# Small loads, position bias and gate bias moved to later places in SyncE's queue of a two-layer block kernel

## The chip, the cores and the metric

The kernel runs on one core of one Trainium2 chip. The metric is the device time of one execution in microseconds; of the kernel before there are three runs, 875.44, 871.27 and 868.7 us, with a median of 871.27 us. All inputs and outputs are 32-bit floats, the sequence has 256 tokens (two tiles of 128) and the model width is 1024.

## The reference

Two transformer layers follow each other. Only the first is touched by the change, and of it the first third:

```python
h = rmsnorm(x, pre_mix_w[l])
proj = h @ w_in[l]                 # q_a k_a | v_a q_b | k_b v_b | gate_a | gate_b
gates = jax.nn.sigmoid(proj[..., o0:] + b_gate[l])
lam = jnp.exp(jnp.sum(lq1 * lk1)) - jnp.exp(jnp.sum(lq2 * lk2)) + lambda_init
y_a = diff_attention(q_a, k_a, v_a, lam, subln_w[l], lambda_init)
y_b = neighbourhood_attention_2d(q_b, k_b, v_b, rpb[l])
merged = g_a * (y_a @ w_branch_a[l]) + g_b * (y_b @ w_branch_b[l])
x = x + rmsnorm(merged @ w_out[l], post_mix_w[l])
```

`diff_attention` (four heads with two maps each, a penalty on the distance between tokens) needs `lam` and `subln_w`. `neighbourhood_attention_2d` (eight heads) adds a position bias from `rpb`, masked outside a window of 16 columns. The second layer turns part of its queries and keys by sines and cosines of `positions_2`; those tables are made early, together with `lam`.

## The kernel before, in words

The weights of all matrix products are cut into 257 units of 128 rows by up to 1024 columns, numbered from 0 in the order in which they are used: units 0 to 7 belong to `qk_a`, 8 to 15 to `v_a_q_b`, 16 to 23 to `k_b_v_b`, 24 to 31 to `gate_a`. A unit goes through a ring of nine slots (`RING`). SyncE (SP) issues two loads of 256 KB for it (`weights`, L452), after waiting until TensorE (PE) is done with the unit nine before it. ScalarE (ACT) rounds the unit to a high part (L523), VectorE (DVE) subtracts that from the raw values for a low part (L1020, two inputs in SBUF), and PE multiplies both token tiles with it, six matmuls of 512 columns for each tile (L805). The first tile is called t0, the second t1.

All engines work in order through one list of steps, made by `timeline()`. ACT and DVE make units ready in advance: before each matmul step they first prepare all units up to six beyond those used so far. Work of the attention is put between the products of a group: `setup` (the sines, `lam`, the distance table; on DVE L1335 to L1368, on ACT two function tables and three short activations) stands inside `qk_a` for t1, the turns of queries and keys inside `v_a_q_b`, the eight steps of the first attention inside `k_b_v_b`. When a product is finished, its accumulator is copied away: for `v_a_q_b` ACT copies the half q_b (L552) and DVE the half v_a (L1059), in the order of the list. `k_b_v_b` uses the same accumulators, so PE's first matmul of unit 16 waits for both copies of t0, and that for t1 for those of t1.

SP's queue is one list, too: x, a gain, units 0 to 8, then another gain, four rows of lambda, `subln_w`, the positions and sixteen loads of position bias (L476, each for half the partitions and one head, six rows of 64 values per partition), then the units from 9 on. After unit 20 come four loads of gate bias into the same tile `gates` in which the position bias was delivered, behind a wait for GpSimd (POOL). POOL makes the masked bias `minus_bias` from the position bias, in one pass over it (L1470) and four selecting passes (L1476, L1479), and after it a few dozen short mask operations; its next task is the norm of the first attention (L1397).

Of the kernel before, what the change touches and what calls it, by code (L numbers as in the profile page):

```python
# [29 lines left out]
P = 128  # L30
SEQ = 256
TOKS = SEQ // P
# [8 lines left out]
DA_HEADS, NA_HEADS, HD = 4, 8, 64  # L41
# [7 lines left out]
RING = 9  # L49
# [39 lines left out]
def timeline(last=None):  # L89
# [5 lines left out]
    def do(*step):  # L95
        return ("do",) + step
# [53 lines left out]
    out.append(do("norm_turn", "mix", 0))  # L150
    out.append(do("first_norm", 1))
    whole("qk_a", 0, do("norm_turn", "mix", 1), 3)
    whole("qk_a", 1, do("setup"), 1)
    mm("v_a_q_b", 2, [[do("qk_a_turn", 0)], [do("qk_a_turn", 1)]], 1, 4)
    q = [[] for _ in range(24)]
    q[0].append(do("q_b_turn", 0))
    q[1].append(do("q_b_turn", 1))
# [75 lines left out]
def program(nc, known, last, ins, out):  # L233
# [6 lines left out]
    with ctx:  # L240
# [190 lines left out]
        def _(sp):  # L431
# [5 lines left out]
            def bc(ap, n=P):  # L437

                return ap.to_broadcast([n, ap.shape[-1]]) if ap.shape[0] == 1 else ap
# [17 lines left out]
            load_x(1)  # L457
            for u in range(1, RING):
                weights(u)
            sp.dma_start(gain[:, 1, :], bc(dram["post_mix_w"])).then_inc(*tick("gain1", "out", 16))  # L460
            for n, name in enumerate(("lambda_q1", "lambda_k1", "lambda_q2", "lambda_k2")):
                load_small(lam_in[:, n, :], bc(dram[name]), name)
            load_small(sub_w[:, :], bc(dram["subln_w"]), "subln_w")
            for t in range(TOKS):
                load_small(pos_i[:, t:t + 1], dram["positions_2"][:, t * P:(t + 1) * P].rearrange("a p -> p a"),
                           "positions")


            flat = gates1.rearrange("p g t d -> p (g t d)")
            for r in range(2):  # L470
                for h in range(NA_HEADS):
                    src = bass.AP(tensor=dram["rpb"].tensor,
                                  offset=h * RPB_HEAD + (5 - r) * RPB_ROW + NA_COLS - 1 - (GRID - 1),
                                  ap=[[1, GRID], [RPB_ROW, 6], [1, GRID]])
                    dst = flat[r * GRID:(r + 1) * GRID, h * 6 * GRID:(h + 1) * 6 * GRID]
                    sp.dma_start(dst.rearrange("p (t j) -> p t j", t=6), src)\  # L476
                        .then_inc(*tick("bias_loaded", (r, h), 16))
            for u in range(RING, n_units):
                weights(u)
                if u == FIRST["gate_b"] + 4:  # L480

                    sp.wait_ge(*at("scored", ("da", 7)))
                    for t in range(TOKS):
                        sp.dma_start(x[:, t, :], dram["x"][0, t * P:(t + 1) * P, :])\
                            .then_inc(*tick("x_again", None, 16))
                if u == FIRST["up0"] + 4 and last != 1:

                    sp.wait_ge(*at("merged", ("merged", 1)))
                    for key, dst, src in (("cq", cq_w, bc(dram["mla_norm_cq_2"])),
                                          ("ckv", ckv_w, bc(dram["mla_norm_ckv_2"])),  # L490
                                          ("gln", gln_w, bc(dram["gla_norm_2"])),
                                          ("gb", gb_w, bc(dram["gla_b_gate_2"])),
                                          ("gate2", wg2, dram["gla_w_gate2_2"][0])):
                        sp.dma_start(dst[:, :], src).then_inc(*tick("small2_loaded", None, 16))
                if u == 20:

                    sp.wait_ge(*at("pool", "bias_masked"))
                    for g in range(2):
                        for t in range(TOKS):
                            sp.dma_start(gates1[:, g, t, :], bc(dram["b_gate"][:, g * D:(g + 1) * D]))\  # L500
                                .then_inc(*tick("gate_bias", None, 16))
            for t in range(TOKS):
                if last == 1:
                    sp.wait_ge(*at("residual", ("down", t)))
                    src = x[:, t, :]
                else:
                    sp.wait_ge(*at("normed", ("final", t)))
                    src = row[:, t, :]
                sp.dma_start(out[0, t * P:(t + 1) * P, :], src).then_inc(*tick("stored", t, 16))
# [501 lines left out]
        def _(dve):  # L1011
# [320 lines left out]
            def setup():  # L1332

                for i in range(16):
                    m = nc.vector.memset(inv[:, i:i + 1], 1.0 / (10000.0 ** (i / 16)))  # L1335
                for n in range(4):
                    m = nc.vector.memset(stat("q_scale", 4)[:, n:n + 1], -HD ** -0.5 * 4.0 ** (n + 1))
                then(m)
                dve.wait_ge(*at("small_loaded", "positions"))
                then(nc.vector.tensor_copy(pos_f[:, :], pos_i[:, :]))  # L1340
# [26 lines left out]
                then(nc.vector.tensor_tensor(lam[:, 2:3], lam[:, 0:1], lam[:, 1:2], ALU.subtract))  # L1367
                signal(nc.vector.tensor_scalar(lam[:, 2:3], lam[:, 2:3], 0.8 - 0.6, None, ALU.add), "vec", "lambda", True)  # L1368

            for i, st in enumerate(steps):  # L1370
                if st[0] == "mm":
                    advance(ahead_of(i))
                elif st[0] == "take":
                    take(*st[1:])
                elif st[0] == "ahead":
                    advance(st[1])
                else:
                    step(*st[1:])
# [180 lines left out]
```

## Time and profile before

| what | value |
|---|---|
| median of three runs | 871.27 us (868.7 to 875.44) |
| span of the profiled execution, first to last instruction | 869.5 us |
| time around that span | not listed; the median of the runs lies 1.8 us above the span |
| PE busy | 801.1 us (92% of the span) |
| DVE busy | 490.7 us (56%) |
| ACT busy | 380.8 us (44%) |
| POOL busy | 85.7 us (10%) |
| PE's mean granted clock | 0.971 of full speed |

The profile is of one execution. A line of a timeline gives the start, the time to the end of the last of a run of equal instructions, the engine, the line, the operation, the tiles, their shapes and count, and in brackets the idle time in front of it with what ended it. An instruction that has to share something with another engine shows as a longer one, not as idle time.

### The profile page before, as it was taken

What the parts mean: (1) busy time and instruction counts of PE and PEld (TensorE: products, weight loads), DVE (VectorE), ACT (ScalarE), POOL (GpSimd) and SP (SyncE); (2) the same over time, 40 slices, a digit from 0 to 9 for tenths busy, and PEclk for the clock granted to TensorE, in tenths of its full rate; (3) what the DMA queues carried; (4) which work ended last, traced back from release to release, by engine and by line L of the source; (5) the groups of instructions that cost most, each with busy time, mean ns of one, the idle gap of its engine ahead of it and who ended that gap; (6) DMA issues with size and microseconds to landing.
All of it is one profiled execution on the core that took longest, in us unless ns stands there. A gap on an engine that the chain in (4) does not pass through costs nothing. (4 is left out here: it accounts for less than half of the span.)

```text
span 869.5 us, 10395 instructions
## 1 busy us (share of the span) xinstructions
PE 801.1 (92%) x4032; PEld 659.8 (76%) x4032; DVE 490.7 (56%) x671; ACT 380.8 (44%) x571; POOL 85.7 (10%) x125
## 2 busy tenths in 40 slices
PE   7899898899989999899988996799799999999996
PEld 6687776778778888878877875678677888888785
DVE  4496754366756555564456537744376665555642
ACT  4455644543444443353344453345334444434431
POOL 3194000000100000000112123220000000000000
PEclk8999999999999999999989997799999999999999
DMA  9876343235656553565454742223235455536731
GB/s 324 199 236 243 97 137 106 97 121 170 196 194 202 182 178 127 181 229 176 135 176 129 223 135 74 79 92 122 70 123 194 145 191 183 184 118 196 233 132 48
DMA packets 84528, 138.60 MB, mean 159 GB/s; under 512 B 16880, under 2 KB 24448, under 8 KB 84480
## 3 DMA queue, kind: packets, MB, share of 16 engines
q1 hardware_dynamic: 83760, 135.32, 48.4%
q10 hardware_dynamic: 720, 2.62, 0.9%
q8 instruction: 32, 0.52, 0.2%
q14 instruction: 16, 0.13, 0.0%
HBM read 136.86 MB, written 1.05 MB: 159 GB/s over the span
## 5 line engine op out<-in xcount | busy, mean ns | idle before, releaser
L1020 DVE TENSOR_TENSOR weights_low<-weights_raw,weights_high 128x1024 fp32r<-128x1024 f32 (+4 forms) x257 | 305.4, 1217 | 143.3 <-ACT weights_high L523 141.4
L523 ACT ACTIVATE weights_high<-weights_raw 128x1024 fp32r<-128x1024 f32 (+4 forms) x257 | 248.9, 1002 | 101.4 <-DMA weights_raw<-in_w_in_dram 25.9
L805 PE MATMUL acc<-weights_high,h_high 128*128 128x512 f32 (+4 forms) x768 | 238.8, 393 | 25.7 <-DVE weights_low L1020 14.2
L805 PE MATMUL acc<-weights_low,h_high 128*128 128x512 f32 (+4 forms) x768 | 230.1, 381 | 0.0
L805 PE MATMUL acc<-weights_high,h_low 128*128 128x512 f32 (+4 forms) x768 | 228.6, 379 | 0.0
L805 PEld LDWEIGHTS acc<-weights_high,h_high 128*128 128x128 f32 x768 | 136.3, 192 | 56.0 <-DVE weights_low L1020 18.0
L805 PEld LDWEIGHTS acc<-weights_low,h_high 128*128 128x128 f32 x768 | 142.8, 192 | 27.4
L805 PEld LDWEIGHTS acc<-weights_high,h_low 128*128 128x128 f32 x768 | 142.3, 191 | 27.6
L1397 POOL TENSOR_SCALAR stats<-stats 128x1 f32<-128x1 f32 (+1 forms) x22 | 5.7, 259 | 671.5 <-ACT row L535 612.5
L805 PE MATMUL acc<-weights_high,y_high 128*128 128x512 f32 (+1 forms) x148 | 49.7, 418 | 2.5 <-DVE gates L1067 1.3
L805 PE MATMUL acc<-weights_low,y_high 128*128 128x512 f32 (+1 forms) x148 | 47.8, 406 | 0.0
L805 PE MATMUL acc<-weights_high,y_low 128*128 128x512 f32 (+1 forms) x148 | 47.2, 401 | 0.0
L654 ACT ACTIVATE probs<-probs,stats 128x256 f32<-128x256 f32 (+1 forms) x48 | 23.1, 483 | 49.6 <-DVE stats L1201 49.6
L569 ACT ACTIVATE silu_tmp<-acc 128x512 f32<-128x512 f32 (+1 forms) x24 | 13.4, 560 | 63.7 <-PE acc L805 63.7
L1102 DVE SCALAR_TENSOR_TENSOR silu_tmp<-silu_tmp,acc 128x512 f32<-128x512 f32 (+1 forms) x24 | 15.4, 643 | 43.3 <-ACT silu_tmp L569 43.3
L1038 DVE SCALAR_TENSOR_TENSOR y_low<-aux,y_high 128x512 fp32r<-128x512 f32 (+1 forms) x20 | 12.8, 650 | 41.8 <-ACT y_high L530 41.8
L805 PE MATMUL acc<-weights_high,f_high 128*128 128x512 f32 x112 | 35.3, 396 | 0.0
L805 PE MATMUL acc<-weights_high,f_low 128*128 128x512 f32 x112 | 35.2, 395 | 0.0
L805 PE MATMUL acc<-weights_low,f_high 128*128 128x512 f32 x112 | 35.2, 395 | 0.0
L805 PEld LDWEIGHTS acc<-weights_low,y_high 128*128 128x128 f32 x148 | 29.6, 201 | 6.0
L805 PEld LDWEIGHTS acc<-weights_high,y_low 128*128 128x128 f32 x148 | 29.5, 200 | 6.0
L805 PEld LDWEIGHTS acc<-weights_high,y_high 128*128 128x128 f32 x148 | 27.3, 198 | 8.6 <-DVE weights_low L1020 2.3
(207 smaller groups left out, 663.2 us busy)
## 6 DMA issues: line engine op xcount, KB each, us to landing
weights_raw<-in_w_in_dram SPq DMA_DIRECT2D x136, 256.0 KB, 4.1
weights_raw<-in_w_down_dram SPq DMA_DIRECT2D x44, 256.0 KB, 4.0
weights_raw<-in_ffn_w_down_dram SPq DMA_DIRECT2D x44, 256.0 KB, 3.9
weights_raw<-in_w_gate_dram SPq DMA_DIRECT2D x40, 256.0 KB, 3.6
weights_raw<-in_w_up_dram SPq DMA_DIRECT2D x40, 256.0 KB, 4.3
weights_raw<-in_ffn_w_gate_dram SPq DMA_DIRECT2D x40, 256.0 KB, 3.6
weights_raw<-in_ffn_w_up_dram SPq DMA_DIRECT2D x40, 256.0 KB, 4.3
weights_raw<-in_w_out_dram SPq DMA_DIRECT2D x32, 256.0 KB, 3.3
```

Source lines behind the costliest of these rows:

```text
L523: nc.scalar.activation(hi[:, u % RING, 0:w], raw[:, u % RING, 0:w], ACT.Copy)\
L569: nc.scalar.activation(fe[:, t, 0:w], a0[:, 0:w], ACT.Tanh, scale=0.5)\
L654: j = nc.scalar.activation(T[:, i % 2, hb * 256:hb * 256 + n], T[:, i % 2, hb * 256:hb * 256 + n], ACT.Exp, scale=-1.0, bias=stat(("min", ...
L805: i = nc.tensor.matmul(acc[:, 2 * t + b, 0:width], lhs[:, k0, sl], w[:, u % RING, d:d + width], start=(kt == 0 and n == 0), stop=(kt == kt ...
L1020: nc.vector.tensor_tensor(lo[:, u % RING, 0:w], raw[:, u % RING, 0:w], hi[:, u % RING, 0:w].bitcast(F32), ALU.subtract)\
L1038: nc.vector.scalar_tensor_tensor(dst[1][:, kt0:kt0 + n, s], aux[bank][:, 0:n * P].rearrange("p (k s) -> p k s", k=n), scale, dst[0][:, kt0 ...
L1102: then(nc.vector.scalar_tensor_tensor(e, e, 1.0, a0[:, 0:w], ALU.add, ALU.mult))
L1397: then(g.tensor_scalar(ms, stat(("ss", key), width), 1.0 / n, EPS, ALU.mult, ALU.add))
```

## The change

In SP's list the second gain, lambda, `subln_w`, positions and the position bias leave their place in front of unit 9. Lambda and `subln_w` are issued after unit 10, the positions after unit 11, and the position bias in pairs (both halves of one head) after each of the units 12 to 19. The gate bias, with its wait for POOL, moves from behind unit 20 to behind unit 30, and the second gain goes behind it. In the list of steps `setup` moves from the second product of `qk_a` into `v_a_q_b`, behind its tenth step, and four memsets of scale factors leave `setup` for the start of DVE's list.

```diff
     whole("qk_a", 0, do("norm_turn", "mix", 1), 3)
-    whole("qk_a", 1, do("setup"), 1)
-    mm("v_a_q_b", 2, [[do("qk_a_turn", 0)], [do("qk_a_turn", 1)]], 1, 4)
+    whole("qk_a", 1)
+    mm("v_a_q_b", 2, [[do("qk_a_turn", 0)], [do("qk_a_turn", 1)], [do("setup")]], 1, 4)
...
-            sp.dma_start(gain[:, 1, :], bc(dram["post_mix_w"])).then_inc(*tick("gain1", "out", 16))
-            for n, name in enumerate(("lambda_q1", "lambda_k1", "lambda_q2", "lambda_k2")):
-                load_small(lam_in[:, n, :], bc(dram[name]), name)
-            load_small(sub_w[:, :], bc(dram["subln_w"]), "subln_w")
-            for t in range(TOKS):
-                load_small(pos_i[:, t:t + 1], dram["positions_2"][:, t * P:(t + 1) * P].rearrange("a p -> p a"),
-                           "positions")
...
             for u in range(RING, n_units):
                 weights(u)
+                if u == RING + 1:
+                    for n, name in enumerate(("lambda_q1", "lambda_k1", "lambda_q2", "lambda_k2")):
+                        load_small(lam_in[:, n, :], bc(dram[name]), name)
+                    load_small(sub_w[:, :], bc(dram["subln_w"]), "subln_w")
+                if u == RING + 2:
+                    for t in range(TOKS):
+                        load_small(pos_i[:, t:t + 1], dram["positions_2"][:, t * P:(t + 1) * P]
+                                   .rearrange("a p -> p a"), "positions")
+                if RING + 3 <= u < RING + 3 + NA_HEADS:
+                    for r in range(2):
+                        load_bias(r, u - RING - 3)
...
-                if u == 20:
+                if u == 30:
 
                     sp.wait_ge(*at("pool", "bias_masked"))
                     for g in range(2):
                         for t in range(TOKS):
                             sp.dma_start(gates1[:, g, t, :], bc(dram["b_gate"][:, g * D:(g + 1) * D]))\
                                 .then_inc(*tick("gate_bias", None, 16))
+                    sp.dma_start(gain[:, 1, :], bc(dram["post_mix_w"])).then_inc(*tick("gain1", "out", 16))
```

SP's queue of the kernel before, from unit 1 to unit 20 and the gate bias behind it (two loads a unit):

```order
L452 DMA weights_raw<-in_w_in_dram 128x512 x16
L460 DMA gain<-in_post_mix_w_dram 128x1024
L442 DMA lambda_in<-in_lambda_q_dram 128x64
...
L442 DMA subln_bc<-in_subln_w_dram 128x128
L442 DMA positions<-in_positions_dram 128x1 x2
L476 DMA gates<-in_rpb_dram 64x6x64 x16
L452 DMA weights_raw<-in_w_in_dram 128x512 x24
L500 DMA gates<-in_b_gate_dram 128x1024 x4
```

The same stretch of SP's queue with the change:

```order
L452 DMA weights_raw<-in_w_in_dram 128x512 x20
L442 DMA lambda_in<-in_lambda_q_dram 128x64
...
L442 DMA subln_bc<-in_subln_w_dram 128x128
L452 DMA weights_raw<-in_w_in_dram 128x512 x2
L442 DMA positions<-in_positions_dram 128x1 x2
L452 DMA weights_raw<-in_w_in_dram 128x512 x2
L468 DMA gates<-in_rpb_dram 64x6x64 x2
...
L452 DMA weights_raw<-in_w_in_dram 128x512 x22
L504 DMA gates<-in_b_gate_dram 128x1024 x4
L506 DMA gain<-in_post_mix_w_dram 128x1024
```

Units 9 and 10 now stand directly behind unit 8. Unit 11 has five small loads in front of it, unit 12 the two of the positions, and each of the units 13 to 20 one pair of the position bias. Unit 17 has five pairs ahead of it, the last pair stands behind unit 19.

DVE's list before, from the low parts of units 6 to 8 to the first copy of v_a (the rows of `setup` are those from `inverse_period` to `lambda`):

```order
L1020 TENSOR_TENSOR weights_low<-weights_raw,weights_high 128x1024 x3
L1335 MEMSET inverse_period 128x1 x16
...
L1368 TENSOR_SCALAR lambda<-lambda 128x1
L1020 TENSOR_TENSOR weights_low<-weights_raw,weights_high 128x1024 x5
L1172 TENSOR_TENSOR q_a_T<-aux,stats 64x4x128 x2
L1020 TENSOR_TENSOR weights_low<-weights_raw,weights_high 128x1024 x2
...
L1020 TENSOR_TENSOR weights_low<-weights_raw,weights_high 128x1024 x4
L1059 COPY v_a<-acc 128x512
```

The same stretch with the change:

```order
L1025 TENSOR_TENSOR weights_low<-weights_raw,weights_high 128x1024 x8
L1177 TENSOR_TENSOR q_a_T<-aux,stats 64x4x128 x2
...
L1025 TENSOR_TENSOR weights_low<-weights_raw,weights_high 128x1024 x2
L1340 MEMSET inverse_period 128x1 x16
...
L1371 TENSOR_SCALAR lambda<-lambda 128x1
L1025 TENSOR_TENSOR weights_low<-weights_raw,weights_high 128x1024 x2
L1064 COPY v_a<-acc 128x512
```

`setup` stood between the low parts of units 8 and 9. Now it stands between those of units 17 and 18, and only the low parts of units 18 and 19 are between it and the copy of v_a. On ACT it stands between the high parts of the same units.

## Rows read from the trace of the kernel before

**Rows 1.** Stretches: length, busy time of each engine, PE's clock, DMA share, GB/s.

```profile
40.00:50.00 10.00, 6.81 (x27) 5.32 (x26) 7.52 (x3) 7.85 (x9) 9.44 (x4) 0.83 0.89 330
70.00:80.00 10.00, 10.00 (x49) 8.40 (x50) 4.84 (x14) 6.45 (x15) 5.04 (x16) 1.00 0.66 231
```

**Rows 2.** Timeline of PE: units 8, 9, a turn, and unit 16's first.

```profile
39.30 0.62 PE L805 MATMUL acc<-weights_high,h_high 128*128 128x512 f32 x2
...
40.21 0.61 PE L805 MATMUL acc<-weights_high,h_low 128*128 128x512 f32 x2
44.01 1.14 PE L805 MATMUL acc<-weights_high,h_high 128*128 128x512 f32 x2 [3.19 <-DVE weights_low L1020]
...
46.66 1.47 PE L775 MATMUL aux<-ident,row 128*128 128x128 f32 x8
...
68.15 0.70 PE L805 MATMUL acc<-weights_high,h_high 128*128 128x512 f32 x2
```

**Rows 3.** Timeline of ACT: high parts of units 9 and 10, copy of `qk_a` t1.

```profile
41.32 1.06 ACT L523 ACTIVATE weights_high<-weights_raw 128x1024 fp32r<-128x1024 f32 x1 [7.97 <-DMA weights_raw<-in_w_in_dram]
42.63 1.06 ACT L523 ACTIVATE weights_high<-weights_raw 128x1024 fp32r<-128x1024 f32 x1 [0.25 <-DMA weights_raw<-in_w_in_dram]
...
46.28 1.00 ACT L547 ACTIVATE row<-acc 128x1024 f32<-128x1024 f32 x1
```

**Rows 4.** Timeline of SP: small loads, position bias, the units behind them.

```profile
11.81 0.55 SPq L442 DMA_DIRECT2D lambda_in<-in_lambda_q_dram  x1
...
15.45 1.15 SPq L442 DMA_DIRECT2D positions<-in_positions_dram  x2
16.64 16.68 SPq L476 DMA_DIRECT2D gates<-in_rpb_dram  x16
33.36 24.69 SPq L452 DMA_DIRECT2D weights_raw<-in_w_in_dram  x24
```

**Rows 5.** Line L476, loads issued between 16 and 18 us: ns of issue, landing.

```profile
L476 SPq DMA_DIRECT2D gates<-in_rpb_dram x2: 747/938/1130, 16.6 to 17.4; - x2
DMA to landing us min/median/max: 6.6/6.6/6.6
```

**Rows 6.** Line L476, the last two loads (issued at 32.0 and 32.7 us).

```profile
DMA to landing us min/median/max: 4.6/5.9/7.3
```

**Rows 7.** Line L452 between 74 and 80 us: weights with nothing ahead.

```profile
DMA to landing us min/median/max: 2.6/2.7/2.9
```

**Rows 8.** Timeline of DVE: first and last of `setup`, copy of v_a, first score.

```profile
28.65 0.23 DVE L1335 MEMSET inverse_period<- 128x1 f32 x16 [0.87 <-PE acc L805]
...
33.58 0.15 DVE L1368 TENSOR_SCALAR lambda<-lambda 128x1 f32<-128x1 f32 x1
...
67.35 0.69 DVE L1059 COPY v_a<-acc 128x512 f32<-128x512 f32 x1
...
74.09 0.42 DVE L1201 CUSTOM_DVE_ANT_0 probs<-aux,distance 128x256 f32<-128x256 f32 x1
```

**Rows 9.** Timeline of POOL: first bias pass, last of four selecting passes, what follows.

```profile
40.13 2.76 POOL L1470 TENSOR_SCALAR minus_bias<-gates 128x3072 f32<-128x3072 f32 x1 [22.35 <-DMA gates<-in_rpb_dram]
...
53.19 3.24 POOL L1479 TENSOR_SCALAR_AFFINE_SELECT minus_bias<-minus_bias 64x2304 f32<-64x2304 f32 x1
...
75.94 0.10 POOL L1510 MEMSET minus_half<- 128x4 f32 x1
105.75 0.20 POOL L1397 TENSOR_SCALAR stats<-stats 128x4 f32<-128x4 f32 x1 [29.71 <-DVE stats L1222]
```

**Rows 10.** Line L1020 from 42.4 to 57 us, then from 58 to 75 us.

```profile
L1020 DVE TENSOR_TENSOR weights_low<-weights_raw,weights_high x5: 1477/3459/3475, 42.5 to 54.0; 128x1024 fp32r<-128x1024 f32 x5
L1020 DVE TENSOR_TENSOR weights_low<-weights_raw,weights_high x8: 1218/1226/1259, 58.8 to 72.9; 128x1024 fp32r<-128x1024 f32 x8
```

**Rows 11.** Timeline of ACT in the first attention: two successive high parts.

```profile
84.34 1.05 ACT L523 ACTIVATE weights_high<-weights_raw 128x1024 fp32r<-128x1024 f32 x1
...
88.63 1.04 ACT L523 ACTIVATE weights_high<-weights_raw 128x1024 fp32r<-128x1024 f32 x1
```

More of the change, by code:

```diff
@@ L469, in _ @@
-            flat = gates1.rearrange("p g t d -> p (g t d)")
[L470 to L477, printed above, removed]
+            flat = gates1.rearrange("p g t d -> p (g t d)")
@@ L478, in _, with load_bias @@
+            def load_bias(r, h):
+                src = bass.AP(tensor=dram["rpb"].tensor,
+                              offset=h * RPB_HEAD + (5 - r) * RPB_ROW + NA_COLS - 1 - (GRID - 1),
+                              ap=[[1, GRID], [RPB_ROW, 6], [1, GRID]])
+                dst = flat[r * GRID:(r + 1) * GRID, h * 6 * GRID:(h + 1) * 6 * GRID]
+                sp.dma_start(dst.rearrange("p (t j) -> p t j", t=6), src)\
+                    .then_inc(*tick("bias_loaded", (r, h), 16))
             for u in range(RING, n_units):
@@ L1335, in setup @@
                     m = nc.vector.memset(inv[:, i:i + 1], 1.0 / (10000.0 ** (i / 16)))
-                for n in range(4):
-                    m = nc.vector.memset(stat("q_scale", 4)[:, n:n + 1], -HD ** -0.5 * 4.0 ** (n + 1))
                 then(m)
@@ L1368, in setup @@
                 signal(nc.vector.tensor_scalar(lam[:, 2:3], lam[:, 2:3], 0.8 - 0.6, None, ALU.add), "vec", "lambda", True)
+            for n in range(4):
+                m = nc.vector.memset(stat("q_scale", 4)[:, n:n + 1], -HD ** -0.5 * 4.0 ** (n + 1))
+            then(m)
             for i, st in enumerate(steps):
```

## The prediction

> **What bounds the kernel now.** I read the busy times by stretch first. Between 40 and 50 us PE is busy for only 6.81 us and its mean clock is 0.83 of full speed, while the DMA engines are nearly full; between 70 and 80 us PE is busy throughout at full clock [rows 1]. So there is a hole near 40 us, and the change is aimed at it. The chain of waits that ended last reaches back only into the second layer, so what a hole in the first is worth has to be followed. Everything behind the place is in order on each engine and PE is the fullest of them, so a delay that PE keeps to the end of the first attention shifts the rest one to one.
>
> PE's timeline shows the hole. Unit 8's three pairs of matmuls start at 39.30 to 40.21 us, 0.455 us apart, so PE could begin unit 9 at 40.66 us; it begins at 44.01 [rows 2]. It waits for DVE's low part, DVE for ACT's high part, and ACT had waited 7.97 us for the load [rows 3]. SP's timeline tells why: sixteen loads of position bias keep the queue from 16.64 to 33.32 us, and unit 9 is issued behind them at 33.36 [rows 4]. From the landing times, the first bias load lands at 16.6 + 6.6 = 23.2 us and the last at 32.7 + 7.3 = 40.0 [rows 5, 6]: fifteen steps of 1.12 us.
>
> **What comes off.** Slot 0 is free when the first unit of `qk_a` t1 is done. Eight units of 1.365 us end at 39.30, so that is at 29.75. Unit 9 is then issued at once (two loads, 0.9 us) and lands 2.7 us after its second issue, as weights with nothing ahead do [rows 7]: about 33.2 us, and with 1.0 us on ACT and 1.2 on DVE it is ready at 35.5, 5 us early. Off come the 3.35 us from 40.66 to 44.01, and the slow half-clock that follows: unit 9 takes from 44.01 to 46.66, 2.65 us against 1.365 [rows 2]. Together **4.6 us**.
>
> Unit 10 goes out at 31.2 to 32.1. The five small loads took 3.6 us before (11.81 to 15.45), the positions 1.2 [rows 4]; unit 12 is issued at about 38 and lands at 41 to 41.6. That matters, since ACT's copy of `qk_a` t1 stands behind unit 12's high part in its list (it ran at 46.28 [rows 3]), and PE needs it for unit 8's t1 at 40.66 + 1.365 + 0.8 = 42.8. It is done at 43 to 43.6. That costs 0.2 to 0.8 us; I take 0.3. The second gain, the gate bias and the memsets cost nothing: the first two are needed long after and now land during the attention, where ACT prepares units six ahead, and DVE idles at its start.
>
> **What comes back, first part: `setup`.** From unit 12 on a unit and a bias pair take turns in SP's queue. The price of this mixture is in no row. If the pair keeps its 1.12 us a load and a unit its 1.31 (41.32 to 42.63 [rows 3]), a turn takes 3.55 us. If the queue runs at issue speed, with bias loads at their shortest (0.75 [rows 5]) and 0.9 a unit, it takes 2.4. Unit 17 has five pairs ahead, so it lands at 58 us by the first and at 53 by the second. I take the first: unit 9 itself, issued right behind the bias, waited in line until 41.3. The Trainium skill's page "DMA: Bandwidth & Descriptors", section "Queues, rings and completion order", says that each DMA engine consumes descriptors in ring order, which speaks against the change: a unit's load cannot pass the pair in front of it. By that rule the sum is the one below, without it that of the first rival; unit 9's row agrees with it.
>
> DVE and ACT do `setup` only when unit 17 is split. DVE is there at 58 + 1.0 + 1.2 = 60.2 us. `setup` takes from 28.65 to 33.73 us, 5.1 us [rows 8], mostly a relay between DVE and ACT's table loads. Before, both engines had no unit to split at that time, so it was free; now its cover is gone, because the copies of v_a and q_b stand behind it. DVE leaves at 65.3, does the low parts of units 18 and 19 (1.22 each [rows 10], one waiting about 0.8 for ACT), and copies v_a t0 (0.69) to about 69.3. PE, 4.3 us early, is ready for unit 16 at 68.15 - 4.3 = 63.85 [rows 2]. It waits **5.5 us** and starts at 69.4, already 1.2 us later than before.
>
> **Second part: POOL's passes.** The last pair stands two more units and three pairs behind unit 17, 9.2 us, so it lands at 67.2 and the five passes begin there instead of at 40.13 [rows 9]. Beside the selecting passes a low part took 3.46 us, without them 1.22 [rows 10]. At 43 to 57 us PE did not need those low parts yet. Now the passes run beside units 20 to 23, in the first attention. There a slot takes 84.34 to 88.63, 4.29 us [rows 11], and goes in a ring from ACT's high part to DVE's low part, DVE's scores, ACT's exponentials and the next high part. PE is busy all the while [rows 1], so neither of them has time to give back, and what DVE loses there is lost. Unit 20's low part waits 2.3 us for the first pass, hence the copy of v_a t1 and PE's t1; unit 21's waits as much, in part beside PE's slow clock after its stall. The first score, at 74.09 before [rows 8], comes at 76 to 78, the mean 3 us late. The three passes left overlap idle time in the ring, 0 to 2 us; I take 0.5. Nothing gives this back: the ring had no slack.
>
> POOL's short mask operations end 35.9 us after the first pass begins, at 103 instead of 76; the norm that follows was asked for at 105.75 [rows 9] and will be 3 us later, so it stays covered.
>
> **Sum.** First attention 3 + 0.5 = **3.5 us late**, of which about 0.5 may come back because the gate bias no longer delays unit 21: +3. Against the profiled execution that is 869.5 + 3 = 872.5 of span; the median stands 1.8 us above the span, so **874 us** (871.27 + 3). Its own range is 871.5 to 878, from 0 to +6.5.
>
> **Rivals.**
> *The hole is closed and little comes back* (chance 0.27). The queue runs at issue speed: unit 17 lands at 53, `setup` ends at 60.3, v_a t0 is copied at 63.9, about when PE asks. The pairs then end at 60 and the passes meet units 20 to 23, some 2 us. It gives -4.3 + 2 = -2.3: 869, and 867 if the passes find gaps. For it speaks that the two halves of a pair write different partitions, where before eight loads in a row wrote the same; against it, unit 9's wait.
>
> *The passes stand in the attention's ring one after the other* (0.13, slower). The place is DVE between the first score and unit 23's low part; the price is what the five low parts lost before: 1.48 + 4 x 3.46 - 5 x 1.22 = 9.2 us [rows 10]. With `setup` that is -4.3 + 5.5 + 9.2 = +10.4: 881.5. It decides if the last pair lands past 70 us, so that no pass falls before the first score, and if scores and combines are held as well as low parts. No row shows a score beside a pass. The Trainium skill's page "SBUF — State Buffer", section "Who interferes with whom", says that a VectorE instruction with at most one input in SBUF does not contend with GpSimd, one with two does against a GpSimd instruction that reads SBUF. The scores read one input from PSUM; by that rule they go free and the sum stays at +3, which is why this rival gets no more.
>
> *Nothing in sum* (0.10): PE waits as long for v_a as it waited for unit 9, and the passes hide: 871.
>
> **Numbers.** Forecast 0.50, rivals 0.27, 0.13 and 0.10. The range 866.5 to 880.5 reaches over the first rival and to just short of the slower one, whose lower part is in it. About 1% is what a measurement of this kernel can tell from no change, that is 862.6 and 880. No case but the slower one passes either bound: the whole gain at hand is 4.6 us, half of 1%. So faster by over 1% 0.04, within 1% 0.84, slower by over 1% 0.12.
>
> **What would show it.** In the new profile PE goes from unit 8 to 9 without a wait at 40.7 us and at full clock. ACT has units 12 to 17 at intervals of about 3.5 us. PE waits some 5 us for DVE's copy of v_a before unit 16, with `setup` in DVE's row just ahead, and the clock falls there. POOL's first bias pass begins at 65 to 69 us, with low parts of about 3.4 us beside it. I am wrong if unit 17 lands before 54 us, if the passes begin before 62, or if DVE's low parts beside them stay at 1.2 us.

## The result

The changed kernel is slower: 879.52 us median of 8 runs (876.89 to 885.75) against 872.29 for the kernel before on the same chip; the ratio of the two is 1.0111, with a 95% interval of 1.0082 to 1.0140. That is 7 to 12 us, where the forecast had 2.7. The profiled executions span 875.3 and 869.5 us. The prediction had the sign and the places right and the size wrong by a factor of about three; the loss lies above the 0 to 6.5 us that its sum allowed.

The first view is the busy time by stretch, which answers to [rows 1]; the columns are the same.

```profile
40.00:50.00 10.00, 9.55 (x50) 7.93 (x49) 3.74 (x4) 4.06 (x5) 0.00 (x0) 1.00 0.74 173
60.00:70.00 10.00, 1.75 (x8) 1.13 (x6) 6.66 (x38) 6.68 (x10) 0.00 (x0) 0.85 0.74 173
70.00:80.00 10.00, 7.38 (x19) 5.47 (x20) 6.20 (x5) 3.17 (x5) 8.77 (x3) 0.50 0.68 250
```

The hole at 40 us is gone: PE is busy for 9.55 us there at full clock. A larger one has opened at 60 to 70 us (1.75 us busy), and from 70 to 80 us PE works at 0.50 of full speed, that is at 1.2 GHz in place of 2.4. PE's timeline shows both ends, and answers to [rows 2].

```profile
37.30 0.62 PE L810 MATMUL acc<-weights_high,h_high 128*128 128x512 f32 x2
...
38.66 0.62 PE L810 MATMUL acc<-weights_high,h_high 128*128 128x512 f32 x2
...
41.51 0.72 PE L810 MATMUL acc<-weights_high,h_high 128*128 128x512 f32 x2 [0.45 <-ACT row L552]
...
61.14 0.61 PE L810 MATMUL acc<-weights_high,h_low 128*128 128x512 f32 x2
71.35 1.19 PE L810 MATMUL acc<-weights_high,h_high 128*128 128x512 f32 x2 [9.60 <-issue]
...
75.51 1.19 PE L810 MATMUL acc<-weights_high,h_high 128*128 128x512 f32 x2 [1.27 <-DVE v_a L1064]
...
78.21 1.05 PE L780 MATMUL aux<-ident,row 128*128 128x128 f32 x4
79.06 1.84 PE L854 MATMUL aux<-k_a_T,q_a_T 128*128 128x256 f32 x4
80.41 0.94 PE L810 MATMUL acc<-weights_high,h_high 128*128 128x512 f32 x2
```

Unit 9 follows unit 8 without a wait, 37.30 + 1.36 = 38.66. PE finishes `v_a_q_b` at 61.75 and then waits 9.60 us for unit 16, which starts at 71.35 (before: 68.15). Before unit 16's second tile, t1, it waits 1.27 us more and starts at 75.51. The reason for the first of these waits is given as "issue", but DVE's row further down shows the copy of v_a that ends at 71.25.

SP's timeline tells how the loads went; each pair of lines is a unit (x2, two loads) and a bias pair. It answers to [rows 4].

```profile
36.81 1.08 SPq L452 DMA_DIRECT2D weights_raw<-in_w_in_dram  x2
37.94 3.93 SPq L468 DMA_DIRECT2D gates<-in_rpb_dram  x2
...
60.19 1.09 SPq L452 DMA_DIRECT2D weights_raw<-in_w_in_dram  x2
61.32 2.82 SPq L468 DMA_DIRECT2D gates<-in_rpb_dram  x2
64.18 6.33 SPq L452 DMA_DIRECT2D weights_raw<-in_w_in_dram  x8
```

From unit 13 (36.81) to unit 20 (64.18) SP issues without a gap: seven turns in 27.37 us, 3.91 us each. What is issued lands about 7 us later, as the DMA rows of the bias (line L468, all sixteen loads) show beside [rows 5, 6]:

```profile
L468 SPq DMA_DIRECT2D gates<-in_rpb_dram x16: 607/850/2221, 35.4 to 62.1; - x16
...
DMA to landing us min/median/max: 5.9/7.2/8.7
```

ACT's timeline has the arrivals (before: [rows 3]): units 12, 17, 18 with 19, and 20.

```profile
39.49 1.06 ACT L528 ACTIVATE weights_high<-weights_raw 128x1024 fp32r<-128x1024 f32 x1 [0.90 <-DMA weights_raw<-in_w_in_dram]
...
60.17 1.06 ACT L528 ACTIVATE weights_high<-weights_raw 128x1024 fp32r<-128x1024 f32 x1 [2.07 <-DMA weights_raw<-in_w_in_dram]
...
67.03 1.99 ACT L528 ACTIVATE weights_high<-weights_raw 128x1024 fp32r<-128x1024 f32 x2
...
72.10 1.06 ACT L528 ACTIVATE weights_high<-weights_raw 128x1024 fp32r<-128x1024 f32 x1 [2.61 <-DMA weights_raw<-in_w_in_dram]
```

From unit 12 to unit 20 that is eight turns in 32.61 us, 4.08 us each, while PE needs 2.7 us a unit (two tiles of 1.365). DVE's timeline, which answers to [rows 8], shows what the late units do:

```profile
61.26 1.23 DVE L1025 TENSOR_TENSOR weights_low<-weights_raw,weights_high 128x1024 fp32r<-128x1024 f32 x1 [1.91 <-ACT weights_high L528]
62.44 0.28 DVE L1340 MEMSET inverse_period<- 128x1 f32 x16
...
67.35 0.15 DVE L1371 TENSOR_SCALAR lambda<-lambda 128x1 f32<-128x1 f32 x1
68.17 2.36 DVE L1025 TENSOR_TENSOR weights_low<-weights_raw,weights_high 128x1024 fp32r<-128x1024 f32 x2 [0.67 <-ACT weights_high L528]
70.56 0.69 DVE L1064 COPY v_a<-acc 128x512 f32<-128x512 f32 x1
73.19 1.58 DVE L1025 TENSOR_TENSOR weights_low<-weights_raw,weights_high 128x1024 fp32r<-128x1024 f32 x1 [1.94 <-ACT weights_high L528]
74.69 0.68 DVE L1064 COPY v_a<-acc 128x512 f32<-128x512 f32 x1
75.29 2.87 DVE L1025 TENSOR_TENSOR weights_low<-weights_raw,weights_high 128x1024 fp32r<-128x1024 f32 x1
80.93 0.42 DVE L1206 CUSTOM_DVE_ANT_0 probs<-aux,distance 128x256 f32<-128x256 f32 x1 [2.77 <-PE aux L854]
...
83.82 2.91 DVE L1025 TENSOR_TENSOR weights_low<-weights_raw,weights_high 128x1024 fp32r<-128x1024 f32 x1 [2.11 <-ACT weights_high L528]
86.66 0.41 DVE L1206 CUSTOM_DVE_ANT_0 probs<-aux,distance 128x256 f32<-128x256 f32 x1
```

`setup` runs from 62.44 to 67.50, the first copy of v_a comes at 70.56 behind units 18 and 19, the second at 74.69 behind unit 20, whose load was late. The first score stands at 80.93, 6.8 us later than before (74.09), the second at 86.66, since unit 22's low part took 2.91 us. POOL's passes (before: [rows 9]) are why that took so long:

```profile
70.94 2.76 POOL L1476 TENSOR_SCALAR minus_bias<-gates 128x3072 f32<-128x3072 f32 x1 [53.15 <-DMA gates<-in_rpb_dram]
73.85 3.25 POOL L1482 TENSOR_SCALAR_AFFINE_SELECT minus_bias<-minus_bias 64x2304 f32<-64x2304 f32 x1
...
80.62 2.45 POOL L1482 TENSOR_SCALAR_AFFINE_SELECT minus_bias<-minus_bias 64x2304 f32<-64x2304 f32 x1
83.21 2.45 POOL L1485 TENSOR_SCALAR_AFFINE_SELECT minus_bias<-minus_bias 64x2304 f32<-64x2304 f32 x1
```

The low part at 83.82 lies beside the last pass. The score at 80.93 lies beside the fourth, and took 0.42 us all the same. The Trainium skill's page "SBUF — State Buffer", section "Who interferes with whom", has it so: a VectorE instruction with one input in SBUF (a score reads its other input from PSUM) does not contend with GpSimd, one with two does, against a GpSimd instruction that reads SBUF, as these passes do. The trace agrees on both.

Unit 8 already began 2.0 us sooner than before (37.30 against 39.30), with only the four memsets of the change ahead of it (under 0.2 us). PE's mean clock from 15 to 20 us was 0.50 in the trace of before and 0.92 in this one; in the trace of the control with the copies in front (below), where nothing differs from before up to there, it was 1.00. So where PE gets half the clock near the start differs between executions. Counted from unit 8, the first score is 8.8 us later than before and the second 10.6. For this reason the experiments are compared by their ratios first, and by their traces for the order of things.

### The profile page after: what moved, and what is told of

It reads as the page before. It is cut to its first block and busy times, and to the rows that moved or that the text cites. A ratio compares the mean times of both kernels' runs of the same rounds, so it can differ in the third digit from the quotient of the medians.

```text
span 875.3 us, 10396 instructions
## 1 busy us (share of the span) xinstructions
PE 799.3 (91%) x4032; PEld 657.4 (75%) x4032; DVE 485.6 (55%) x671; ACT 381.1 (44%) x571; POOL 81.3 (9%) x125
## 5 line engine op out<-in xcount | busy, mean ns | idle before, releaser
L1025 DVE TENSOR_TENSOR weights_low<-weights_raw,weights_high 128x1024 fp32r<-128x1024 f32 (+4 forms) x257 | 300.2, 1195 | 158.5 <-ACT weights_high L528 156.6
```

What stands on the lines that cost most here:

```text
L1025: nc.vector.tensor_tensor(lo[:, u % RING, 0:w], raw[:, u % RING, 0:w], hi[:, u % RING, 0:w].bitcast(F32), ALU.subtract)\
```

## The experiments

Three things came with the change that the kernel before did not have at 60 to 75 us: the **late setup**, the **late loads** (bias pairs between units 12 and 20) and the **late passes** of POOL. The theory after the result was that they overlap: each holds DVE's copies of v_a, so that taking one away gives little. Its rival is the prediction's way of reckoning: each has a price, and the prices add. Three edits take them out one by one. A fourth late thing, the small loads in front of units 11 and 12, goes with the setup in the first of them.

**Edit A, setup back**: small loads and positions in front of unit 9, setup in `qk_a`.

```diff
-    whole("qk_a", 1)
-    mm("v_a_q_b", 2, [[do("qk_a_turn", 0)], [do("qk_a_turn", 1)], [do("setup")]], 1, 4)
+    whole("qk_a", 1, do("setup"), 1)
+    mm("v_a_q_b", 2, [[do("qk_a_turn", 0)], [do("qk_a_turn", 1)]], 1, 4)
...
+            for n, name in enumerate(("lambda_q1", "lambda_k1", "lambda_q2", "lambda_k2")):
+                load_small(lam_in[:, n, :], bc(dram[name]), name)
+            load_small(sub_w[:, :], bc(dram["subln_w"]), "subln_w")
...
             for u in range(RING, n_units):
                 weights(u)
-                if u == RING + 1:
...
-                if u == RING + 2:
...
```

**Edit B, cheap loads**: the same bytes from 64 long rows of the weights in place of 384 pieces of 256 bytes (the position bias is left out of what is computed).

```diff
-                src = bass.AP(tensor=dram["rpb"].tensor,
-                              offset=h * RPB_HEAD + (5 - r) * RPB_ROW + NA_COLS - 1 - (GRID - 1),
-                              ap=[[1, GRID], [RPB_ROW, 6], [1, GRID]])
+                src = dram["w_in"][0, r * GRID:(r + 1) * GRID, h * 6 * GRID:(h + 1) * 6 * GRID]
...
-                sp.dma_start(dst.rearrange("p (t j) -> p t j", t=6), src)\
+                sp.dma_start(dst, src)\
```

**Edit C, no selects**: POOL's four selecting passes go, the first pass stays and signals in their place (the mask is left out of what is computed).

```diff
-            then(g.tensor_scalar(nb, flat.rearrange("p (k j) -> p k j", j=GRID)[:, :, ::-1], -1.0, 0.0,
-                                 ALU.mult, ALU.add))
...
-                then(g.affine_select(out=part, in_=part, compare_op=ALU.is_ge, fill=FAR, base=edge,
...
+            done(g.tensor_scalar(nb, flat.rearrange("p (k j) -> p k j", j=GRID)[:, :, ::-1], -1.0, 0.0,
+                                 ALU.mult, ALU.add), "pool", "bias_masked")
```

All are made from the changed kernel. Edit A:

> From the changed kernel: the small loads and the positions go back in front of unit 9 and the setup back into qk_a; the eight pairs of position-bias loads stay between units 11 to 20 and the gate bias stays behind unit 30. Loads theory (pairs delay units 17 to 20): unit 20 still lands at about 72 us and its low part holds the copy of v_a tile 1, so unit 16's second tile still starts at about 75 us; time 876 to 879 against 872.3 before. Setup theory (5.1 us of DVE in front of low parts 18 and 19): v_a's first copy comes at about 65.5 us, PE waits about 4 us less, time about 874. Passes theory (POOL in the attention): passes stay at 70.9 us or later, 877 to 879 as well, but then with unit 16 starting on time.

Edit B:

> From the changed kernel: each of the sixteen position-bias loads takes the same bytes from 64 long rows of a weight matrix in place of 384 pieces of 256 bytes (the position bias is left out of what is computed); places in the queue are unchanged. Loads theory: units 12 to 17 come at 2.4 to 2.7 us each, unit 17 lands at 50 to 53 us, the setup is hidden, passes start at about 55 us, time 866 to 870. Setup theory: unit 16 still starts at 70 us or later and the time stays at 876 or more.

Edit C:

> From the changed kernel: POOL's four selecting passes are left out (the mask of the second attention is left out of what is computed); late setup and late loads stay. Overlap theory (setup, late loads and passes each hold DVE's copies of v_a, so that taking one away gives little): the copies still come at 70 to 74 us behind the setup and unit 20's load; only what the passes cost behind them goes, 1.5 to 3 us; time 2 to 4 us over before. Passes theory: the passes are the whole loss, time 2 to 5 us under before.

Edits A and B:

> From the changed kernel: setup, small loads and positions back where they were before, and the sixteen bias loads from long rows (the position bias is left out of what is computed); only the passes and their new time stay. Overlap theory: low parts 18 and 19 stand beside the passes, 3.4 us each, v_a's first copy comes at 65 to 67 us, PE waits 2 to 4 us, about what the closed hole gave; time within 2 us of before. Sum theory (each cause has a price of its own): the setup's 5 us are gone from the 7 of the long-row kernel with late setup, and the time is 2 us over before or lower.

Edits A, B and C:

> From the changed kernel: setup back, bias loads from long rows, and the four selecting passes left out (position bias and mask are left out of what is computed). Nothing that comes back is left, so this prices the closed hole alone: 3.5 to 5.5 us under before if the hole and its slow clock are worth what was said (4.6); 0 to 1 us under before if the start is bound by something else that the hole hid.

Edits B and C:

> From the changed kernel: bias loads from long rows and the four selecting passes left out (position bias and mask are left out of what is computed); the setup stays late. Overlap theory: the setup holds v_a behind it by itself, unit 17 is split at 57 us, the setup ends at 62, low parts 18 and 19 at 64.5, v_a at 65, PE waits 2 to 3 us and two more for the second tile's; 4 to 8 us over the kernel with nothing left (864.5), so 868.5 to 872.5. If the setup costs only with late loads or passes beside it, 864 to 867.

Edits A and C:

> From the changed kernel: setup, small loads and positions back as before and the four selecting passes left out (the mask is left out of what is computed); the bias pairs stay between the units. Overlap theory: units 19 and 20 land at 65 and 70 us, v_a's copies at 66.7 and 72.3 as with the passes, 6 to 10 us over the kernel with nothing left, so 870.5 to 874.5. If the loads cost only through the passes that they delay, 864 to 867.

Measured, with the ratio to the kernel before and its 95% interval, that ratio in us (times 871, about the median of before), and from each trace the start of unit 16 on PE and of the first score on DVE:

| What stays late | Edits | Ratio | us | Unit 16 | First score |
|---|---|---|---|---|---|
| nothing | A, B, C | 0.9924 (0.9896 to 0.9952) | -6.6 | 61.08 | 65.83 |
| passes | A, B | 0.9958 (0.9934 to 0.9982) | -3.7 | 63.95 | 70.24 |
| setup | B, C | 1.0005 (0.9980 to 1.0030) | +0.4 | 67.76 | 73.69 |
| loads | A, C | 1.0073 (1.0048 to 1.0098) | +6.4 | 69.76 | 80.57 |
| setup, loads | C | 1.0072 (1.0044 to 1.0100) | +6.3 | 71.28 | 80.07 |
| setup, passes | B | 1.0080 (1.0053 to 1.0106) | +7.0 | 71.80 | 78.79 |
| loads, passes | A | 1.0089 (1.0058 to 1.0119) | +7.8 | 67.52 | 78.76 |
| all three | none | 1.0111 (1.0082 to 1.0140) | +9.7 | 71.35 | 80.93 |

The first row prices the closed hole: 6.6 us (4 to 9), with the later gate bias in it. It is not the hole alone: these kernels leave out the selects and the small pieces, which the kernel before has, and the first of POOL's passes stays late in every row. From there one thing alone costs 13.0 us if it is the loads, 7.1 the setup, 3.0 the passes; a difference of two such ratios is uncertain by some 3 us (the half-widths 0.0028 and 0.0025 together). Added up they would be 23.0 us; all three together cost 16.3, a gap that is uncertain by about as much as its size. What is clear of that noise is that setup and loads share: beside the late loads the setup costs nothing more (6.4 and 6.3). The passes add 1.4 to 6.6 us, most beside the late setup; beside the loads alone their 1.4 is not told apart from none.

The 7.1 us of the row "setup" are not all the setup's. Edit A takes the late small loads out as well, and where they are late PE waits in front of unit 8's second tile for ACT's copy of `qk_a` t1, which stands behind unit 12's high part. In the trace with edits B and C it reads:

```profile
43.55 0.73 PE L808 MATMUL acc<-weights_high,h_high 128*128 128x512 f32 x2 [3.11 <-ACT row L550]
```

After that wait PE ran at half clock for some 3 us, and the stretch from there to the next turn took 1.6 us longer than in the changed kernel (43.55 to 50.73 against 41.51 to 47.10). Wait and slow stretch are 4.7 us of the 7.9 by which the first score is later than with nothing late. In front of unit 16 PE waits only 2.35 us there. The four other experiments on the changed kernel with late small loads show the wait too (1.89 to 3.04 us), the kernels with edit A none; the changed kernel's own trace has it at 0.45 us.

So overlap holds for setup and loads, and a plain sum is not shown to hold. Neither theory was right throughout. Edit A alone came as the loads theory said (876.63 us), edits B and C as overlap said (871.29). With edits A and B the gain was more than overlap allowed, and what the sum allowed; with edit C the loss was 2 us more than expected, with A and C 3 us more, since I set the loads too low; with all three edits the gain was above the 5.5 us I had as its upper end. Edit B alone gave the setup theory's number and not that of the loads theory: cheap loads did not win, since the setup still held the copies and the passes, coming earlier, met units 18 and 19, whose two low parts took 6.84 us.

DVE's timeline with the loads alone shows the cause by itself, without late setup and selecting passes:

```profile
67.72 1.22 DVE L1023 TENSOR_TENSOR weights_low<-weights_raw,weights_high 128x1024 fp32r<-128x1024 f32 x1 [2.71 <-ACT weights_high L526]
68.97 0.69 DVE L1062 COPY v_a<-acc 128x512 f32<-128x512 f32 x1
72.81 1.52 DVE L1023 TENSOR_TENSOR weights_low<-weights_raw,weights_high 128x1024 fp32r<-128x1024 f32 x1 [3.15 <-ACT weights_high L526]
74.25 0.68 DVE L1062 COPY v_a<-acc 128x512 f32<-128x512 f32 x1
...
80.57 0.42 DVE L1204 CUSTOM_DVE_ANT_0 probs<-aux,distance 128x256 f32<-128x256 f32 x1 [4.51 <-PE aux L852]
```

DVE stands idle in front of each low part, and the copies of v_a stand behind them. With nothing late the same engine's timeline reads:

```profile
60.28 0.69 DVE L1060 COPY v_a<-acc 128x512 f32<-128x512 f32 x1
...
62.03 0.68 DVE L1060 COPY v_a<-acc 128x512 f32<-128x512 f32 x1
...
65.83 0.43 DVE L1202 CUSTOM_DVE_ANT_0 probs<-aux,distance 128x256 f32<-128x256 f32 x1 [1.99 <-PE aux L850]
```

**The setup from the other side.** Here the kernel before gets only the late setup, with its own loads:

```diff
-    whole("qk_a", 1, do("setup"), 1)
-    mm("v_a_q_b", 2, [[do("qk_a_turn", 0)], [do("qk_a_turn", 1)]], 1, 4)
+    whole("qk_a", 1)
+    mm("v_a_q_b", 2, [[do("qk_a_turn", 0)], [do("qk_a_turn", 1)], [do("setup")]], 1, 4)
...
```

> From the kernel before: only the setup's step is moved from qk_a to the third step of v_a_q_b and its four constants ahead of the list; SP's queue is untouched. Setup theory: 5.1 us of DVE stand in front of low parts and v_a's copies, PE waits 4 to 5 us there, time 876 to 878. Loads theory: units 17 to 20 land early, DVE has room, and the hole at unit 9 shrinks by 1 to 4 us, time 869 to 873.

Ratio 1.0080 (1.0052 to 1.0108), +7.0 us, 876.92. This is the setup theory's number, and the clean price of the setup, with no small load moved. That it is so near the 7.1 of the table is chance, since there most of the delay came by the wait at unit 8. Here PE waits in front of unit 16:

```profile
73.60 1.19 PE L805 MATMUL acc<-weights_high,h_high 128*128 128x512 f32 x2 [5.89 <-ACT row L552]
```

**The copies in front.** If the copies of v_a only suffer from their place in the list, they can be moved: no unit beyond 17 is prepared before them.

```diff
-            return max(used_before[i] + RING - LAG, FIRST[name] + kt + 2)
+            n = used_before[i] + RING - LAG
+            if name == "v_a_q_b":
+                n = min(n, FIRST["k_b_v_b"] + 2)
+            return max(n, FIRST[name] + kt + 2)
```

> From the changed kernel: during v_a_q_b DVE and ACT prepare units no further than 17, so that the low parts of units 18 to 20 stand behind the copies of v_a and q_b in their lists and not in front; nothing else changes. Overlap theory: the common point is relieved, v_a's copies come at the setup's end, 67.6 and 68.3 us, unit 16 starts at 68.4 and its second tile at 69.8; the passes then meet low parts 19 to 22; first score at 76 to 79; time 2 to 5 us under the changed kernel, that is 3 to 7 over before. If loads or passes hold PE at units 18 to 20 themselves, PE's wait only moves there and the time stays 8 to 10 us over before.

Ratio 1.0098 (1.0062 to 1.0133), not told apart from the 1.0111 of the changed kernel. The copies came as expected, and unit 16 at 68.86, but DVE's next rows are these:

```profile
68.07 1.29 DVE L1067 COPY v_a<-acc 128x512 f32<-128x512 f32 x2
69.60 2.36 DVE L1028 TENSOR_TENSOR weights_low<-weights_raw,weights_high 128x1024 fp32r<-128x1024 f32 x2 [0.24 <-ACT weights_high L531]
74.64 5.01 DVE L1028 TENSOR_TENSOR weights_low<-weights_raw,weights_high 128x1024 fp32r<-128x1024 f32 x2 [2.67 <-ACT weights_high L531]
79.57 0.41 DVE L1209 CUSTOM_DVE_ANT_0 probs<-aux,distance 128x256 f32<-128x256 f32 x1
```

Unit 20 lands as late as ever, its low part and that of unit 21 take 5.01 us beside the passes, and the first score stands behind them at 79.57. So the copies were only the first place where late loads and passes were felt; the wait moved to the next. The second alternative of the expectation was right.

**PE kept busy in the wait**, to price the half clock:

```diff
             for st in steps:
+                if st == ("mm", "k_b_v_b", 0, 0):
+                    into(3)
+                    for n in range(64):
+                        nc.tensor.transpose(aux[3][:, 0:P], ident[:, :], ident[:, :])
```

> From the changed kernel: PE turns the identity 64 times (about 7 us at full clock, results unused) while it waits for v_a in front of unit 16; nothing else changes. If the half clock from 67 to 81 us is a price of its own, PE now runs unit 16's second tile, the turn and the first scores at full clock, 2.4 us sooner, first score at 78 to 79 us, time 877 and 7 over before. If DVE's low parts, not PE's clock, set the first score, 879 to 880 as the changed kernel.

Ratio 1.0115 (1.0081 to 1.0149), no gain. It does not settle the price:

```profile
62.59 7.15 PE L1015 MATMUL aux<-ident 128*128 128x128 f32 x64
71.42 0.70 PE L810 MATMUL acc<-weights_high,h_high 128*128 128x512 f32 x2 [1.68 <-issue]
...
76.05 1.19 PE L810 MATMUL acc<-weights_high,h_high 128*128 128x512 f32 x2 [3.00 <-DVE v_a L1068]
...
79.59 1.91 PE L854 MATMUL aux<-k_a_T,q_a_T 128*128 128x256 f32 x4
```

Unit 16's first tile now ran at full speed (0.70 us for its first two matmuls, 1.19 before), but then came a second wait of 3.00 us, and after it t1, the turn and the score ran at half. The half clock was moved, not removed.

**Other splits of the bias.** Ten loads in front of unit 9 and six behind unit 12, with setup, small loads and positions where they were before:

```diff
+            PAIRS = [(r, h) for h in range(NA_HEADS) for r in range(2)]
+            for r, h in PAIRS[:10]:
+                load_bias(r, h)
...
-                if RING + 3 <= u < RING + 3 + NA_HEADS:
-                    for r in range(2):
-                        load_bias(r, u - RING - 3)
+                if u == 12:
+                    for r, h in PAIRS[10:]:
+                        load_bias(r, h)
```

> From the changed kernel: small loads and positions in front of unit 9, setup in qk_a, ten bias loads in front of unit 9, the other six behind unit 12, gate bias behind unit 30. Loads theory: the hole at unit 9 loses about six loads at 0.9 to 1.2 us, 5.4 to 7.0 us of loading, most of it won, and units 18 to 20 land in time; time 866 to 869. Passes theory: POOL's passes come about as before and stay in front of the attention; where they don't, 872 or more.

The same with the copies of v_a and q_b in front (the diff above), then with thirteen loads in place of ten, and, as a control, the kernel before with the copies in front:

> The split kernel (setup, small loads and positions as before, ten bias loads in front of unit 9, six behind unit 12, gate bias behind unit 30), and DVE and ACT prepare no unit beyond 17 before the copies of v_a and q_b. Overlap theory: low parts 18 and 19 beside the passes no longer hold v_a, the 4.2 us wait in front of unit 16 falls to under 1, and three of the four us of the hole stay won: 4 to 6 us under the split kernel, that is 869 to 871 and 0 to 3 under before. If low parts beside the passes hold PE further down, the wait moves to units 18 and 19 and the time stays at 874.

> As the split kernel with copies first, but thirteen bias loads in front of unit 9 and three behind unit 12. Hole 3 to 4 us larger than with ten in front, less loading in front of unit 13: within 1.5 us of the one with ten, 869 to 872.

> From the kernel before: only the copies of v_a and q_b put in front of the low and high parts of units 18 to 20 in the lists. Before, PE waited 0.21 us for the copy of v_a, so nothing or at most 0.5 us is to be had: 871 to 872.5. If low parts now come late behind the copies, 1 to 2 us slower.

The split alone measured 1.0055 (1.0030 to 1.0080), a miss: PE still waited 4.18 us in front of unit 16. ACT had waited 5.01 us for unit 13, behind the six loads, and the passes, from 47.85 us to 64.2, lay beside the low parts of units 13 to 17, in front of the copy. With the copies in front it is 0.9998 (0.9974 to 1.0021) with ten and 0.9999 (0.9975 to 1.0024) with thirteen: about 5 us better than the split without, and level with before. The control is 1.0038 (1.0016 to 1.0060), so the copies in front are no gain of their own; they paid beside the split, where low parts were late, and not in the changed kernel.

**The gate bias alone**, behind unit 30 with the second gain, from the kernel before:

```diff
-            sp.dma_start(gain[:, 1, :], bc(dram["post_mix_w"])).then_inc(*tick("gain1", "out", 16))
...
-                if u == 20:
+                if u == 30:
...
+                    sp.dma_start(gain[:, 1, :], bc(dram["post_mix_w"])).then_inc(*tick("gain1", "out", 16))
```

> From the kernel before: only the gate bias and the second gain moved behind unit 30. Forecast's term: 0.5 us less, 870 to 871.5. If the four gate-bias loads now hold the units behind 30, up to 2 us more.

Ratio 0.9984 (0.9963 to 1.0005): -1.4 us, not told apart from none. The edit has two parts and does not price the gate bias by itself: with the second gain gone from the queue, SP issued unit 9 at 32.11 us in place of 33.36, and PE began it at 42.41, 1.6 us sooner than in the trace of before. How far positions drift by themselves the control shows, where nothing ahead of unit 9 differs: it began at 43.27, 0.7 us sooner. None of the kernels that compute everything beats the kernel before beyond its interval.

## Why the prediction was wrong in size

The chain of the forecast is found in the new trace link by link; what failed is above all the size of one term that several links share, and with it a price that the sum set at nothing.

- **The hole.** Forecast 4.6 us off, 0.3 for the copy of `qk_a` t1 and 0.5 back from the gate bias. PE goes from unit 8 to 9 without a wait and at full clock, and with nothing late the gain is 6.6 us (4 to 9): right in the mechanism, and in size within the interval. The 0.3 was too low and came near only by luck: the copy cost 0.45 us in the changed kernel's trace and 1.89 to 3.11 in the five experiments with the same small loads in place. In the changed kernel this is hidden, since PE waits 9.60 us for unit 16 anyway. The 0.5 was not measured by itself.
- **The turn of a unit and a bias pair: the step that failed.** "If the pair keeps its 1.12 us a load and a unit its 1.31, a turn takes 3.55 us." It takes 4.08 on ACT. On SP's queue the seven pairs from 37.94 to 61.32 took 17.98 us, 2.57 each, where 2 x 1.12 = 2.24 was forecast; the seven units beside them (from 36.81) took 1.26 of issue each. The prices came from runs of one kind of load; mixed they were dearer. Half a microsecond in each of eight turns puts unit 17 at 60.2 in place of 58, unit 20 at 72.1 in place of 58 + 3 x 3.55 = 68.65, although this execution's unit 8 began 2.0 us sooner. (By the prediction's own prices 58 should have been 59: unit 12 at 41 to 41.6 and five turns of 3.55.) With long rows of the same bytes a turn took 2.25 us of SP's queue and ACT got units 2.6 us apart, so in this place of the queue the pieces make the price.
- **What hangs on it.** In the sum the loads were only a date for `setup`; units 18 to 20 had landed when DVE came to them. In fact they set the copies by themselves: with loads alone late PE starts unit 16's second tile at 75.08, in the changed kernel at 75.51. That is the 13.0 us in the table, a price that the sum did not have. No run had a turn of 3.55 us, so what the loads would have cost at the forecast's price stays open; the runs show the two sides of it, +6.4 us against the kernel before with pieces (a turn of 4.1) and -6.6 with long rows (about 2.5).
- **Setup.** Forecast 60.2 to 65.3 and 5.1 us long; it ran from 62.44 to 67.50. Moved alone into the kernel before it costs 7.0 us. Right in mechanism and length; beside the late loads it was free.
- **Passes.** Forecast 67.2, measured 70.94. Half a microsecond was allowed for those after the first score; one low part beside them took 2.91 us in place of 1.22, and the second score lost 1.7 more. POOL's later norm stayed covered, as said.
- **The half clock.** Forecast as lying "in part beside" other waits. Unit 16's t1, the turn and the score took 2.70 + 0.85 + 1.35 us from 75.51 to 80.41; at full clock 1.36 + 0.43 + 0.68, so 2.4 us less. It is an estimate from rows; the experiment did not separate it.
- **Its signs of being wrong.** None of the three came: unit 17 landed after 54 us, the passes began after 62, and low parts beside them took 2.87 and 2.91 us. All three looked for a smaller delay than forecast, none for a larger one.

Forecast for the first attention: 3.5 us late. In the trace the first score is 6.84 late and the second 8.55 (86.66 against 78.11), and 2.0 us more when counted from unit 8. The span is only 5.8 us longer, since in that execution PE had a mean clock of 1.00 from 100 to 110 and from 130 to 140 us, the kernel before 0.83 in both.

Of the rivals, the first (little comes back) fell with the turn: unit 17 landed past 54. It would have come true with cheap loads and no setup, and the kernel with only the passes late is there, at -3.7. The slower rival asked for the last pair past 70 us, which came, and for scores held by the passes, which did not: a score beside a pass took 0.42 us. The time came near its number by the loads. That a unit's load waits behind the pair in front of it held: units landed a median 6.9 us after their issue (36 to 66 us), where weights with nothing ahead took 2.7 [rows 7].

## What to carry to other kernels

Do not price a mixed queue from runs of one kind of load: here a turn took 4.08 us, where the prices of such runs added up to 3.55. Ask what each late arrival in it holds, not only the one that is moved: the pairs between the units delayed every unit behind them. When several delays meet at one instruction, their prices need not add, and taking away one can show nothing; take away all, then put them back one at a time. A hole whose filling work has to go somewhere is worth only what the next stretch has to spare: here SP's queue was idle enough before unit 9, and had no gap behind it.

## What was not expected of the hardware

A load of 96 KB cost more than twice as much in SP's queue when it came in pieces of 256 bytes: 2.6 us a pair of loads against 1.11 from rows of 1,536 bytes. Between 36 and 68 us of the changed kernel the DMA engines moved 186 GB/s at a share of 0.77; with long rows, from 36 to 54 us, 278 GB/s with their share full. The Trainium skill's page "DMA: Bandwidth & Descriptors", section "Specifications", puts the smallest transfer that reaches line rate at 512 bytes; the rows agree in direction.

An operation of VectorE on a single column can be held until the end of a pass of GpSimd. With only the setup late, the subtraction that makes `lam`, which has two inputs in SBUF, stood beside the first pass:

```profile
61.75 2.52 DVE L1368 TENSOR_TENSOR lambda<-lambda 128x1 f32<-128x1 f32 x1 [1.03 <-ACT lambda L615]
```

It took 2.52 us, and 0.16 in the changed kernel, where no pass ran. In the trace with only the setup late, POOL's first pass lies there:

```profile
61.49 2.77 POOL L1474 TENSOR_SCALAR minus_bias<-gates 128x3072 f32<-128x3072 f32 x1 [43.88 <-DMA gates<-in_w_in_dram]
```

It ended with the pass, at 64.27 against 64.26. So what such a pass costs depends here on which instruction meets it and not on how long that is.
